# Two transformer-like blocks in one kernel: pieces for the first loads, other places for the first statistic, the small chains and the third convolution tap

**Profile.** The page is one execution under the profiler, slowest core; times in us unless marked ns, Lnnn a source line. Parts: engine busy times, 40 slices in busy tenths (PEclk is TensorE's granted clock), DMA queues, the critical chain, the costliest instruction groups (busy, mean ns, idle before and its releaser), DMA issues.

```text
span 1228.1 us, 26084 instructions
## 1 busy us (share of the span) xinstructions
PE 1202.7 (98%) x9746; PEld 1177.4 (96%) x9746; DVE 855.8 (70%) x1221; ACT 681.4 (55%) x1019; POOL 372.3 (30%) x402
## 2 busy tenths in 40 slices
PE   8999999999999999998999989999999999999996
PEld 8999888999989999998999989999999999999996
DVE  7877666787699999547898586555566768555553
ACT  6597544654566776445754546555445546555442
POOL 3244000430345555212000155444220007444321
PEclk9999999999999999999999999999999999999998
DMA  6567322466626555662634245656765536566662
GB/s 223 174 191 210 114 90 90 131 211 213 227 87 186 179 182 186 208 177 86 187 119 132 76 145 181 187 175 185 259 203 166 169 113 185 183 183 186 191 203 69
DMA packets 56567, 204.52 MB, mean 167 GB/s; under 512 B 6640, under 2 KB 6776, under 8 KB 56368
## 3 DMA queue, kind: packets, MB, share of 16 engines
q1 hardware_dynamic: 54288, 197.35, 52.5%
q0 software_dynamic: 1632, 5.11, 1.2%
q10 hardware_dynamic: 576, 1.05, 0.2%
HBM read 202.43 MB, written 2.63 MB: 167 GB/s over the span
## 4 chain that ended last, share of the span: by engine, by line
PE 91%; DVE 6%; ACT 1%; DMA 1%; POOL 0%; issue 0%; SPq 0%; DVEq 0%; ACTq 0%
PE bank L1320 26%; PE bank L1321 25%; PE bank L1322 25%; PE bank L1579 2%; PE bank L1413 2%; PE bank L1414 2%; PE bank L1415 2%; PE bank L1502 1%; DVE w_lo L656 1%; DVE h_lo L686 1%; DVE work L811 1%; DMA raw<-in_stream 1%; PE bank L1504 1%; DVE work L710 1%; PE bank L1491 1%; DVE work L677 1%
## 5 line engine op out<-in xcount | busy, mean ns | idle before, releaser
L656 DVE TENSOR_TENSOR w_lo<-raw,w_hi 128x1024 fp32r<-128x1024 f32 x374 | 488.0, 1313 | 151.1 <-ACT w_hi L268 147.7
L1320 PE MATMUL bank<-h_hi,w_hi 128*128 128x256 f32 x1888 | 542.6, 287 | 11.1 <-DVE h_lo L686 6.4
L1321 PE MATMUL bank<-h_lo,w_hi 128*128 128x256 f32 x1888 | 535.7, 284 | 0.0
L1322 PE MATMUL bank<-h_hi,w_lo 128*128 128x256 f32 x1888 | 535.6, 284 | 0.0
L268 ACT ACTIVATE w_hi<-raw 128x1024 fp32r<-128x1024 f32 x374 | 391.9, 1052 | 200.7 <-PE bank L1322 190.0
L1320 PEld LDWEIGHTS bank<-h_hi,w_hi 128*128 128x128 f32 x1888 | 363.5, 193 | 17.8 <-issue 7.6
L1321 PEld LDWEIGHTS bank<-h_lo,w_hi 128*128 128x128 f32 x1888 | 363.8, 193 | 0.3
L1322 PEld LDWEIGHTS bank<-h_hi,w_lo 128*128 128x128 f32 x1888 | 363.5, 193 | 0.0
L1320 PE MATMUL bank<-u_hi,w_hi 128*128 128x256 f32 x868 | 247.5, 285 | 3.1 <-DVE u_lo L1065 2.0
L1321 PE MATMUL bank<-u_lo,w_hi 128*128 128x256 f32 x868 | 246.2, 284 | 0.0
L1322 PE MATMUL bank<-u_hi,w_lo 128*128 128x256 f32 x868 | 246.1, 284 | 0.0
(11 more groups left out here) (228 smaller groups left out, 1219.3 us busy)
## 6 DMA issues: line engine op xcount, KB each, us to landing
raw<-in_stream SPq DMA_DIRECT2D x374, 512.0 KB, 3.7
bias_rows<-bias_row POOLq DMA_DIRECT2D x1, 1536.0 KB, 15.7
work<-in_x_t SPq DMA_DIRECT2D x2, 512.0 KB, 6.2
work<-in_x_t POOLq DMA_DIRECT2D x1, 1024.0 KB, 6.4
work<-bias_rows POOLq DMA_DIRECT2D x1, 1024.0 KB, 12.7
out<-work ACTq DMA_DIRECT2D x4, 256.0 KB, 2.5
work<-in_lmask POOLq DMA_DIRECT2D x1, 512.0 KB, 8.2
work<-bias_rows POOLq DMA_DIRECT2D x1, 512.0 KB, 8.3
```

The source lines that it names most:

```text
L656: v.tensor_tensor(w_lo[:, slot, :], raw[:, slot, :], w_hi[:, slot, :].bitcast(F32), ALU.subtract).then_inc(lo_ready, 1)
L1320: mm(out, w_hi[:, slot, s], r_hi, start=start, stop=False)
L1321: mm(out, w_hi[:, slot, s], r_lo, start=False, stop=False)
L1322: return mm(out, w_lo[:, slot, s], r_hi, start=False, stop=stop)
```

**Starting point.**

- median of three runs: 1228.63 us (1227.04 to 1228.88)
- profiled execution, its time: 1229.91 us
- profiled execution, its span: 1228.1 us
- mean granted TensorE clock: 0.993
- TensorE busy: 1202.7 us, 98%
- VectorE busy: 855.8 us, 70%
- ScalarE busy: 681.4 us, 55%
- GpSimd busy: 372.3 us, 30%
- chain that ended last, TensorE's share: 91%

**Reference program.**

```python
h = rms_norm(x, mix_norm_pre)
proj = einsum("bsd,de->bse", h, w_in)
xa, ga, q, k, v, f_logit, g_a, g_b = split(proj, offs)     # xa: 1280 columns, v: 1024
xc = causal_dwconv(xa, conv_a_w, conv_a_b)                 # 4 taps per channel
r = sigmoid(einsum("bshi,hij->bshj", xc, w_a) + b_a)       # "gates"
i = sigmoid(einsum("bshi,hij->bshj", xc, w_x) + b_x)
```

**Change tried.** The first weight part is loaded in two halves and the input in three pieces (two, two and four feature blocks), alternating; the first part's high and low halves are made by halves too. The small GpSimd loads wait for the last input piece. TensorE warms up with 16 matmuls in place of 24 and sums the squares after tile 2. ScalarE takes part 1's high half ahead of the squares. On VectorE two small chains (`stage_parameters`, `forget_weights`) go into the convolution's third and fourth rounds. The convolution's third VectorE tap, and the high copies behind it, go from the xa phase into the values' phase. Cut to its core:

```diff
         def _(sp):
             sp.dma_start(par[:, :], par_d).then_inc(par_in, 16)
-            for n in range(RING):
-                if n < 2:
-                    half = slice(n * C // 2, (n + 1) * C // 2)
-                    sp.dma_start(X[:, half, :], x_d[:, half, :]).then_inc(x_in[n], 16)
+            sp.dma_start(X[:, X_PIECES[0], :], x_d[:, X_PIECES[0], :]).then_inc(x_in[0], 16)
+            sp.dma_start(raw[:, 0, HALF[0]], stream[0, :, HALF[0]]).then_inc(first_in, 16)
+            sp.dma_start(X[:, X_PIECES[1], :], x_d[:, X_PIECES[1], :]).then_inc(x_in[1], 16)
+            sp.dma_start(raw[:, 0, HALF[1]], stream[0, :, HALF[1]]).then_inc(landed[0], 16)
+            sp.dma_start(X[:, X_PIECES[2], :], x_d[:, X_PIECES[2], :]).then_inc(x_in[2], 16)
+            for n in range(1, RING):
                 sp.dma_start(raw[:, n, :], stream[n]).then_inc(landed[n], 16)
...
# ScalarE
-            for c in range(C):
+            for half in range(2):
+                split("mix", 2 * half)
+                split("mix", 2 * half + 1)
+                act.wait_ge(landed[0] if half else first_in, 16)
+                A(w_hi[:, 0, HALF[half]], raw[:, 0, HALF[half]], ACT.Copy).then_inc(hi_ready if half else hi_first, 1)
+            for c in range(4, C):
                 split("mix", c)
-                if c % 4 == 3:
-                    hi(0, 0, c // 4)
+            hi(0, 0, 1)
             for c in range(C):
                 A(SQ[:, c, :], X[:, c, :], ACT.Square).then_inc(sq_ready, 1)
                 if c % 4 == 3:
                     hi(0, 0, 2 + c // 4)
+            for t in range(2):
+                multiplied(PART["xa"] + t)
+                hi(0, 0, PART["xa"] + t + HI_AHEAD)
             rms("mix")
...
-                for t in pair:
-                    if p >= 1:
-                        act.wait_ge(taps_done, t - 1)
-                        A(u_hi[:, t - 2, :], XC[:, t - 2, :], ACT.Copy).then_inc(xch_ready, 1)
-            for t in (R - 2, R - 1):
+
+            def conv_hi(t):
                 act.wait_ge(taps_done, t + 1)
                 A(u_hi[:, t, :], XC[:, t, :], ACT.Copy).then_inc(xch_ready, 1)
...
                 if n == 4:
                     logarithms()
                     A(touch, touch, ACT.Sigmoid)
+                for t in {0: range(0, 2), 2: range(2, 6), 4: range(6, R)}.get(n, []):
+                    conv_hi(t)
...
# VectorE
+            lo(0, 0, 1)
             lo(0, 0, 2)
             step("xa", 0)
+            step("xa", 1)
             rstd("mix")
...
-                for t in pair:
-                    if t >= 1:
-                        step("xa", t)
+                if 2 * p + 2 < R:
+                    step("xa", 2 * p + 2)
                 if p == 3:
                     columns(1)
-                for j in (1, 2, 3):
...
+                tap(p, 1)
+                tap(p, 2)
+                if p == 2:
+                    stage_parameters()
+                if p == 3:
+                    forget_weights()
+                if 2 * p + 3 < R:
+                    step("xa", 2 * p + 3)
...
# VectorE, in the loop over the eight value parts
+                if 1 <= n <= R // 2:
+                    tap(n - 1, 3)
...
# GpSimd
+            pool.wait_ge(x_in[2], 16)
             pool.dma_start(onehot, onehot_d).then_inc(tab_in, 16)
...
# TensorE
-            keep_clock(24)
-            tile(0, 0, 0, low=hl_ready)
+            keep_clock(16)
+            pe.wait_ge(lo_first, 1)
+            for b in range(BLK):
+                if b == BLK // 2:
+                    pe.wait_ge(lo_ready, 1)
+                pe.wait_ge(hl_ready, b + 1)
+                last = three(bank[0][:, 0:S], 0, b, h_hi[:, b, :], h_lo[:, b, :], b == 0, b == BLK - 1)
+            last.then_inc(part_done, 1)
             tile(0, 1, 1)
+            tile(0, 2, 2)
             pair_stat("mix")
+            tile(0, 3, 3)
...
-            for t in range(2, R):
+            for t in range(4, R):
```

More of the change, by code:

```diff
@@ L159, in build @@
         part_done, evacuated = sem("part_done"), sem("evacuated")
-        x_in = [sem(f"x_half_in{i}") for i in range(2)]
+        x_in = [sem(f"x_tiles_in{i}") for i in range(3)]
+        first_in, hi_first, lo_first = sem("first_half_in"), sem("hi_first_half"), sem("lo_first_half")
         par_in, wf_in, tab_in, cst_in, x_back, lm_in, bias_in = (
@@ L232, in build @@
         H_COUNT = {n: 8 * i for i, n in enumerate(["mix", "ffn", "n0", "f0", "n1", "f1"])}
+        X_PIECES = [slice(0, 2), slice(2, 4), slice(4, C)]
+        HALF = [slice(0, BLK * P // 2), slice(BLK * P // 2, BLK * P)]
         @block.sync
@@ L286, in split @@
                 if norm == "mix":
-                    act.wait_ge(x_in[2 * c // C], 16)
+                    act.wait_ge(x_in[min(c // 2, 2)], 16)
                 else:
@@ L310, in _ @@
                 multiplied(PART["xa"] + 2 * p)
-                hi(0, 0, PART["xa"] + 2 * p + HI_AHEAD)
+                if p >= 1:
+                    hi(0, 0, PART["xa"] + 2 * p + HI_AHEAD)
                 for t in pair:
@@ L316, in _ @@
                 multiplied(PART["xa"] + 2 * p + 1)
-                hi(0, 0, PART["xa"] + 2 * p + 1 + HI_AHEAD)
-                if p == 0:
+                if p >= 1:
+                    hi(0, 0, PART["xa"] + 2 * p + 1 + HI_AHEAD)
+                if p == 1:
                     act.wait_ge(ext_mm, 1)
                     A(ext, bank[5][0:H_MOBA, 0:EXT], ACT.Copy).then_inc(ext_ready, 1)
-                for t in pair:
-                    if p >= 1:
-                        act.wait_ge(taps_done, t - 1)
-                        A(u_hi[:, t - 2, :], XC[:, t - 2, :], ACT.Copy).then_inc(xch_ready, 1)
-            for t in (R - 2, R - 1):
+            def conv_hi(t):
                 act.wait_ge(taps_done, t + 1)
@@ L720, in _ @@
             dve.wait_ge(par_in, 16)
-            for c in range(C):
-                h_low("mix", c)
[L723 to L735, removed]
+            for half in range(2):
+                h_low("mix", 2 * half)
+                h_low("mix", 2 * half + 1)
+                dve.wait_ge(hi_ready if half else hi_first, 1)
+                v.tensor_tensor(w_lo[:, 0, HALF[half]], raw[:, 0, HALF[half]], w_hi[:, 0, HALF[half]].bitcast(F32),
+                                ALU.subtract).then_inc(lo_ready if half else lo_first, 1)
@@ L736, in _, with stage_parameters @@
+            for c in range(4, C):
+                h_low("mix", c)
+            lo(0, 0, 1)
             lo(0, 0, 2)
             step("xa", 0)
+            step("xa", 1)
             rstd("mix")
+            def stage_parameters():
+                l0, l1 = (par[:, COLS["lb"] + C * r:COLS["lb"] + C * r + C] for r in range(2))
+                chain.wait(v.tensor_tensor(der[:, D_LB:D_LB + C], l0, l1, ALU.max))
+                for r, l in enumerate((l0, l1)):
+                    v.tensor_tensor(der[:, D_E + C * r:D_E + C * r + C], l, der[:, D_LB:D_LB + C],
+                                    ALU.subtract).then_inc(der_ready, 1)
@@ new lines, in forget_weights, with tap @@
+            def forget_weights():
+                dve.wait_ge(wf_in, 16)
+                v.tensor_copy(WF_HI, wf[:, :]).then_inc(wf_split, 1)
+                dve.wait_ge(wf_split, 1)
+                v.tensor_tensor(WF_LO, wf[:, :], WF_HI.bitcast(F32), ALU.subtract).then_inc(wf_split, 1)
+            def tap(p, j):
+                for t in (2 * p, 2 * p + 1):
+                    if j == 1:
+                        dve.wait_ge(xc_tap, t + 1)
+                    else:
+                        dve.wait_ge(tap_step, 4 * p + 2 * (j - 2) + t % 2 + 1)
+                    ins = v.scalar_tensor_tensor(out=XC[:, t, j:S], in0=XA[:, t, 0:S - j],
+                                                 scalar=col("conv_w", (3 - j) * R + t), in1=XC[:, t, j:S],
+                                                 op0=ALU.mult, op1=ALU.add)
+                    ins.then_inc(taps_done if j == 3 else tap_step, 1)
```

**After the run.**

| | before | after |
|---|---|---|
| median, same chip | 1228.69 us (1227.04 to 1228.88, 4 runs) | 1240.24 us (1239.57 to 1241.77, 4 runs) |
| profiled execution, its time and its span | 1229.91, 1228.1 us | 1239.57, 1237.7 us |
| mean granted TensorE clock | 0.993 | 0.992 |
| TensorE busy | 1202.7 us | 1203.2 us |
| ScalarE, VectorE, GpSimd busy | 681.4, 855.8, 372.3 us | 681.3, 852.7, 370.7 us |

What follows compares the result with a forecast made beforehand. TensorE was taken to set the time. To 1228.6 us the prediction added 2.8 for the gates' later start, with the opening's gain already counted, and 1.5 for the lower clock: 1232.9 us, range 1229.8 to 1236.

Steps and rivals of the forecast that it cites:

- That TensorE stays without a pause until the values are done: From the opening through the values: TensorE multiplies without a new pause, starts 2.8 us earlier and ends the values at 66.9.
- The opening: Kernel start: tile 1 at 13.4 us, the pause before tile 2 closed, tile 4 at 23.0, a gain of 2.8 us.
- the statistic and the table product: Between tile 1 and tile 4: the squares' sum and the table product were allowed about 0.9 us of TensorE time.
- The gates' pause: Between values and gates: TensorE idles 5.6 us for late low parts, until 72.5; the gates start 2.8 us later than before.
- The clock behind that pause: First matmuls of the gates: after 5.6 us of idleness they run at 1.2 GHz, costing an estimated 1.5 us.

**Why the prediction was wrong.**

The direction, the pause ahead of the gates and its clock were forecast. 1232.9 us was predicted with 1229.8 to 1236 as range, and 1240.24 us came, because a second pause was not seen and the gain at the start was put too high.

The main cause of the 11.6 us is two pauses of TensorE, 4.09 us ahead of the forget logits and 4.61 us ahead of the gates, and the lower clock behind each, which costs 1.61 and 1.37 us more. With the split of the forget weights alone put in its early place the kernel took 1235.3 us, with only the convolution's taps and copies of the values' phase taken earlier 1234.8, and with both 1229.3, which is 1.0008 of the kernel before (0.9998 to 1.0017).

- **That TensorE stays without a pause until the values are done: this step failed.** The prediction had it start the values 2.8 us earlier and end them at 66.9 us. It counted only the work that was moved in front of the gates, and gave no term to the small chain that splits the forget weights: this was taken to be in time though it had been moved into the fourth of VectorE's five convolution rounds. In the changed kernel these weights are ready at 46.6 us, and TensorE asks for them at 42.57. With the 1.61 us of clock this is 5.7 us that the prediction did not have. The reason is not the chain, which takes about half a microsecond. VectorE's round evacuates two tiles, then waits 1.78 us for a high half that ScalarE makes only behind two taps that themselves wait for the evacuation; the change's order, with the low halves made two parts further ahead, brought this wait. It is the same 1.78 us with the third tap put back, and the kernel before does not have it. A round takes 6.4 to 6.7 us against 5.76 of TensorE, and the lag adds up. The kernel before had rounds of 6.27 us, so the slack was not there before either, but it split the forget weights ahead of the rounds, by 16.4 us. With the taps put ahead of the low halves and the chain left where it is, a round takes 5.0 to 5.4 us, the pause is gone, and the kernel took 1234.3 us.
- **The opening, predicted as a gain of 2.8 us: 1.35 us.** Tile 1 was put at 13.4 and came at 13.46. The term that was mis-sized is that of the statistic and the table product: 0.9 us was allowed, but from tile 1 at 13.46 to tile 4 at 24.31 it takes 10.85 us, of which three tiles are 8.67 and so these two, with the changes of operands around them, 2.2. The six matmuls of the statistic alone take 1.1. The 1.35 us is one execution against one; the profiled executions with this opening reached the same place 0 to 1.7 us ahead of it. With both pauses repaired the gain, 1.7 us in that execution, still did not reach the time: within the gates TensorE waited 0.97 us for ScalarE, and it began the next phase at 88.88 us against 88.80 before.
- **The gates' pause, predicted as 5.6 us: 4.61 us.** The mechanism was right: the last four high copies stand behind ScalarE's logarithms and Sigmoid table load. GpSimd's four subtractions took 2.77 us, not 3.24, and the copies began 24.5 us after the values' first matmul, not 25.1.
- **The clock behind that pause, predicted as 1.5 us: 1.37 us.** With the two pauses filled by unused matmuls the clock stayed at 1.00 and the gates took 18.91 us in place of 20.18. The Trainium skill (TensorE: Matmul & The Clock Gate, HAM oscillation — how this bites in real kernels) describes waits of the engine that let its clock fall, so that the next work starts at the lower level, and puts the loss at half of the throttled time. On the loss the trace agrees, with 0.50 from 47.6 to 51.0 us and 1.61 us lost, near half of that. On the start it agrees behind the second pause only: behind the first one, of 4.09 us, the work began at the full clock and lost it 0.9 us later. The prediction read a fall within 3.3 us of idleness from the kernel's end; over the same stretch of the changed kernel the clock read 1.00, so that reading gave no fixed delay, though the term built on it came near.
- **Was it the moved third tap of the convolution?** The gates' pause hangs on it, the other does not. With the third tap and the high copies back in the convolution's rounds and the rest of the change kept, the gates' pause goes, but the forget weights come later still and the pause ahead of the forget logits is 9.12 us; the kernel took 1238.9 us.

The predicted terms and the measured ones close: 4.3 us predicted, 5.7 for the first pause and its clock, 1.45 for the opening, less 1.0 and 0.1 for the second pause and its clock, is 10.3; the trace shows 10.40 at the end of the gates. The medians differ by 11.55, the two profiled executions by 9.66 (1239.57 and 1229.91): the one before ran 1.2 us above its kernel's median, the other 0.7 below. From the start of the next phase to the end, the same program took 1139.3 us in the profile of the kernel before, 1138.5 in that of the changed one, and 1137.0 to 1138.5 in the six variants; what makes this part vary no run shows, and the last 1.15 us of the medians' difference is no larger than this spread and is not placed further.

**What to carry to other kernels.**

Before a small chain moves into a loop round of an engine, compare that engine's round, its waits for the other engines included, with the round of the engine that sets the time: a slack is only there if the round is shorter, or if the engine is far enough ahead when the rounds begin. Look for two engines that wait for each other in one round, and put independent work of the waiting engine between the two halves of such a wait. A gain at the start of a kernel lasts only as far as the engine that meets its own schedule next: here 1.7 us gained ahead of the forget logits was gone at the end of the gates.

**What the runs showed of the hardware.**

- A tap of VectorE (SCALAR_TENSOR_TENSOR, 128x255, two inputs in SBUF) takes 0.47 us at the median, but up to 0.96 us in the kernel before, where GpSimd's subtractions run in the same rounds; in the changed kernel, where GpSimd is idle in that phase, the longest of that phase is 0.49 us. Six of them take 2.45 us in the first round of the kernel before, ahead of GpSimd's first subtraction, and 3.42 in the second, beside two. That is why moving the third tap relieved VectorE of more than the tap: about 1.75 us in each round from the second on. The Trainium skill (SBUF — State Buffer, Who interferes with whom) states that a VectorE instruction with two SBUF inputs contends with a GpSimd instruction that reads SBUF; this trace agrees.
- The clock did not fall during the first pause. It was still 1.00 when TensorE began again at 46.66 us after 4.09 us of idleness and fell 0.9 us later, at 47.6, in the middle of dense work; in the second pause, of 4.61 us, it fell at 78.4, before the work began at 78.80. So the whole price of a pause in clock can come after its end. The window of the first pause:

```profile
42.57:46.66 4.09, 0.00 (x1) 0.00 (x1) 3.35 (x9) 1.62 (x2) 0.00 (x0) 1.00 0.49 164
```

- Over the seven profiles with the changed opening, the end of tile 9 lies between 42.19 and 43.89 us, so that the opening's gain against the one profile of the kernel before (43.92) is anything from 0 to 1.7 us. The spread is there from the start: tile 1 begins anywhere from 13.24 to 14.71 us. Two of the late ones show ScalarE waiting for a load: 1.40 us for the second input piece (the one with 14.71), 1.54 us for the first half of the weight part (14.31), against 0.31 us and none in the changed kernel's profile. Why the loads land at different times no run shows.
